# Unsplit float32 products over all tokens, and one joined up-projection of keys and values per pair of heads

## What was changed

All products over all tokens take the float32 data as loaded: one product in place of three, no `whi`, `wlo`, x_hi and x_lo. The space of `whi` goes to the ring of weight buffers (8 to 13 units of 512 KB over all partitions), and a further buffer of 3 units takes the place of x_lo until the compression's products begin. The scaling of x by its gains moves to VectorE. The up-projections of keys and values of a pair, two tiles of 256 columns with both token halves in one bank each, become one tile of 512 columns with one bank per half; ScalarE empties both parts. Three units of the compression's products move in front of the pair's query product.

```diff
 UNIT = 1024
-RAW_COLS = 8 * UNIT
-HI_COLS = 5 * UNIT
-HI_LATE = 2 * UNIT
+RAW_COLS = 13 * UNIT
...
+ROOM_KB = (None, 72, 32, 0, 116, 36, 56, 108, 18)
 LOAD_UNITS = 2
...
-    lat_turns = [sc.fill(t.last, LAT_TURN + c // 2, "turn_lat_kv", "split", [("ckv", c), ("ckv", c + 1)], c=c, of=scaled) for c in range(0, RANK // P, 2)]
+    lat_turns = [sc.fill(t.last, LAT_TURN + c // 2, "turn_lat_kv", ("act", "dve")[c // 2], [("ckv", c), ("ckv", c + 1)], c=c, of=scaled) for c in range(0, RANK // P, 2)]
...
-            even, odd = (p % 2,), (1 - p % 2,)
-            uk = Tile("ckv", [("mla_w_uk", 2 * p * MLA_NOPE, 2 * MLA_NOPE)], RANK // P, 4, even)
-            uv = Tile("ckv", [("mla_w_uv", 2 * p * DV, 2 * DV)], RANK // P, 4, odd)
-            uq = Tile("cq", [("mla_w_uq", 2 * p * DK, 2 * DK)], RANK // P, 2, even)
+            kv_up = Tile("ckv", [("mla_w_uk", 2 * p * MLA_NOPE, 2 * MLA_NOPE), ("mla_w_uv", 2 * p * DV, 2 * DV)], RANK // P, 2, (0, 1))
+            uq = Tile("cq", [("mla_w_uq", 2 * p * DK, 2 * DK)], RANK // P, 2, (p % 2,))
             pr = {"p": p, "before": pairs[-1] if pairs else None}
             pairs.append(pr)
-            phase1 += uk.units
+            phase1 += kv_up.units
         elif slot > PAIRS:
             phase1 += left[:1]
             del left[:1]
         if one:
             one["turn_q"] = sc.fill(phase1[-1], 0, "turn_q", "act", which="mla", p=one["p"], of=one["q_norm"], old=jobs[-1] if jobs else None)
+        if slot < PAIRS:
+            pr["done_uk"] = sc.empty(kv_up, "done_uk", "act", pair=pr)
+            pr["flat"] = flats["v"]
+            pr["k_norm"] = sc.add(kv_up.last, UK_LATER, Step("mla_k_norm", ("k_rstd", "k_scaled", "k_roped"), pair=pr, shared=shared_key), dve=1)
         if two:
             sc.add(phase1[-1], 0, two["job"]["values"], act=D_O)
         if slot < PAIRS:
-            pr["done_uk"] = sc.empty(uk, "done_uk", "act", later=UK_LATER, pair=pr)
-            phase1 += uv.units
-            pr["done_uv"] = sc.empty(uv, "done_uv", "dve", pair=pr)
-            pr["flat"] = flats["v"]
-            pr["k_norm"] = sc.add(uk.last, UK_LATER, Step("mla_k_norm", ("k_rstd", "k_scaled", "k_roped"), pair=pr, shared=shared_key), dve=1)
+            pr["done_uv"] = sc.empty(kv_up, "done_uv", "act", pair=pr)
         elif one:
             phase1 += left[:2]
             del left[:2]
         if one:
             one["job"] = scores("mla", one["p"], phase1[-1], 0, q=one["turn_q"], k=one["turn_k"], pair=one)
         if slot < PAIRS:
-            phase1 += uq.units
+            phase1 += left[:CMP_AHEAD_OF_Q] + uq.units
+            del left[:CMP_AHEAD_OF_Q]
             pr["done_q"] = sc.empty(uq, "done_q", "own", which="mla", p=p, pair=pr, gates=False)
             pr["q_norm"] = sc.add(uq.last, MQ_NORM, Step("q_norm", ("q_roped", "q_ready"), which="mla", p=p, of=pr["done_q"]))
-        count = CMP_A_SLOT if slot <= PAIRS else len(left)
+        count = CMP_A_SLOT - CMP_AHEAD_OF_Q * (slot < PAIRS) if slot <= PAIRS else len(left)
         phase1 += left[:count]
         del left[:count]
-    mla_uk_last = uv.last
+    mla_uk_last = kv_up.last
...
+    x_done = [(x_squares[-1], "x_sq"), (x_steps[-1], "x_own")]
...
@@ -681,10 +650,10 @@
         [(3 * UNIT, *x_done)],
         [(2 * UNIT,)],
         [(UNIT, (sc.x_means, "x_meant"))],
-        [(HI_LATE, (mla_uk_last, "used")), (HI_COLS - HI_LATE, (kv_units[-1], "used"))],
+        [(3 * UNIT,)],
     ]
 
-    sc.room_ends = {5: vc_last, 6: kc_last, 7: gate_last}
...
-            def split_hi(s, u):
-                if u["opens"]:
-                    act.wait_ge(loaded[u["load"].n % SLOTS], 16 * (u["load"].n // SLOTS + 1))
-                before = sc.hi_place[u][1]
-                if before:
-                    act.wait_ge(sem["used"], s.past(before, "used"))
-                copy(hi_of(u), raw_of(u, raw)).then_inc(sem["hi"], 1)
...
                     nc.scalar.drain()
-                    copy(km[:, :, :, 0:MLA_NOPE], b.rearrange("p (t h n) -> p t h n", t=TT, h=2))
-                    for n in range(2 * TT):
-                        ins = squares(waste_mla, b[:, n * MLA_NOPE:(n + 1) * MLA_NOPE], ms_k[:, GROUPS, n:n + 1], n, scale=DK ** -0.5)
+                    for t in range(TT):
+                        b = ps[s["tile"].banks[t]][:, 0:2 * MLA_NOPE]
+                        copy(km[:, t, :, 0:MLA_NOPE], b.rearrange("p (h n) -> p h n", h=2))
+                        for n in range(2):
+                            ins = squares(waste_mla, b[:, n * MLA_NOPE:(n + 1) * MLA_NOPE], ms_k[:, GROUPS, 2 * t + n:2 * t + n + 1], 2 * t + n, scale=DK ** -0.5)
+                    ins.then_inc(sem["free_act"], 1)
+                elif k == "done_uv":
+                    pr = s["pair"]
+                    act.wait_ge(sem["used"], s.past(s["tile"].last, "used"))
+                    if pr["p"] >= 2:
+
+                        act.wait_ge(sem["valued"], s.past(pr["before"]["before"]["job"]["values"], "valued"))
+                    act.wait_ge(sem["flat_made"], s.past(pr["flat"], "flat_made"))
+                    for t in range(TT):
+                        b = ps[s["tile"].banks[t]][:, 2 * MLA_NOPE:].rearrange("p (h n) -> p h n", h=2)
+                        ins = copy(v_m[:, pr["p"] % 2, t, :, :], b)
                     ins.then_inc(sem["free_act"], 1)
                 elif k == "done_q":
                     b = ps[s["tile"].banks[0]]
...
-            def split_lo(s, u):
-                dve.wait_ge(sem["hi"], u.at["hi"])
-                nc.vector.tensor_tensor(raw_of(u, wlo), raw_of(u, raw), hi_of(u).bitcast(F32), ALU.subtract).then_inc(sem["lo"], 1)
...
+                    if s["q"] == 0:
+                        dve.wait_ge(gcols_in, 16)
+                    dve.wait_ge(x_in[s["q"]], 16)
+                    nc.vector.tensor_tensor(xT[:, q, :], x_raw[:, q, 0:SEQ], gcols[:, q].unsqueeze(2).to_broadcast([P, PIECE, SEQ]),
+                                            ALU.mult).then_inc(sem["x_all"], 1)
+                    nc.vector.tensor_tensor(xS[:, q, :], x_raw[:, q, SEQ:], gcols[:, q].unsqueeze(2).to_broadcast([P, PIECE, OWN]),
+                                            ALU.mult).then_inc(sem["x_own"], 1)
...
-                elif k == "done_uv":
-                    pr = s["pair"]
-                    dve.wait_ge(sem["used"], s.past(s["tile"].last, "used"))
-                    if pr["p"] >= 2:
-
-                        dve.wait_ge(sem["valued"], s.past(pr["before"]["before"]["job"]["values"], "valued"))
-                    dve.wait_ge(sem["flat_made"], s.past(pr["flat"], "flat_made"))
-                    b = ps[s["tile"].banks[0]][:, :].rearrange("p (t h n) -> p t h n", t=TT, h=2)
-                    nc.vector.tensor_copy(v_m[:, pr["p"] % 2, :, :, :], b).then_inc(sem["free_dve"], 1)
...
                 k = s.kind
-                if k == "x_piece":
-                    q = quarter(s["q"])
-                    if s["q"] == 0:
-                        pool.wait_ge(gcols_in, 16)
-                    pool.wait_ge(x_in[s["q"]], 16)
-                    nc.gpsimd.tensor_tensor(xS[:, q, :], x_raw[:, q, SEQ:], gcols[:, q].unsqueeze(2).to_broadcast([P, PIECE, OWN]),
-                                            ALU.mult).then_inc(sem["x_own"], 1)
...
-                            x_hi, x_lo = (x[:, c0 + c, t * P:(t + 1) * P] for x in WIDE[lhs])
+                            x = WIDE[lhs][:, c0 + c, t * P:(t + 1) * P]
                             dst = ps[tile.banks[0]][:, t * width:(t + 1) * width] if shared else ps[tile.banks[t]][:, 0:width]
-
-                            nc.tensor.matmul(dst, x_hi, w_hi, start=first and not (shared and t), stop=False, skip_group_check=shared)
-                            nc.tensor.matmul(dst, x_hi, w_lo, start=False, stop=False, skip_group_check=shared)
-                            ins = nc.tensor.matmul(dst, x_lo, w_hi, start=False, stop=last, skip_group_check=shared)
+                            ins = nc.tensor.matmul(dst, x, w, start=first and not (shared and t), stop=last, skip_group_check=shared)
                     elif lhs in ("hk", "hv"):
...
-                    if s["tile"].plain:
-                        if s["opens"]:
-                            pe.wait_ge(loaded[s["load"].n % SLOTS], 16 * (s["load"].n // SLOTS + 1))
-                    else:
-                        pe.wait_ge(sem["lo"], s.at["lo"])
+                    if s["opens"]:
+                        pe.wait_ge(loaded[s["load"].n % SLOTS], 16 * (s["load"].n // SLOTS + 1))
                     products(s).then_inc(sem["used"], 1)
```

More of the change, by code:

```diff
@@ L17 @@
 F32 = mybir.dt.float32
-F32R = mybir.dt.float32r
 BF16 = mybir.dt.bfloat16
@@ L44 @@
 BOTH = LO_ROW + CROWS
-SPLIT = ("x", "ckv")
 FK_CHUNKS = CMP_LEN * DK // P
@@ L74 @@
 UNIT = 1024
-RAW_COLS = 8 * UNIT
-HI_COLS = 5 * UNIT
-HI_LATE = 2 * UNIT
+RAW_COLS = 13 * UNIT
 CELL = 128
 KEYS = 3
-ROOM_KB = (None, 72, 32, 0, 116, 36, 56, 108)
+ROOM_KB = (None, 72, 32, 0, 116, 36, 56, 108, 18)
```

(109 more changed lines are left out.)

1 line of the change is left out of this document (removed).

## What the kernel has to compute

```python
xn = rmsnorm(x, attn_norm_g)
proj = xn @ w_in                                   # (256, 2048) @ (2048, 12144)
(cq, ckv, kr, q_nsa, kc, vc, ks, vs, kw, vw, g_nsa, g_merge) = jnp.split(proj, offsets, axis=-1)
q = rmsnorm(cq, mla_q_lat_g) @ mla_w_uq            # 16 heads of 192
ckv = rmsnorm(ckv, mla_kv_lat_g)
k_nope, v = ckv @ mla_w_uk, ckv @ mla_w_uv         # (256, 512) @ (512, 2048) each
y_mla = causal_attention(q, [k_nope, kr], v) @ w_proj_mla
y_nsa = (g0 * compressed + g1 * selected + g2 * window) @ w_proj_nsa
h = x + (sig(g_mla) * y_mla + sig(g_nsa) * y_nsa) @ w_out
out = h + (silu(hn @ w_ffn_gate) * (hn @ w_ffn_up)) @ w_ffn_down     # hn = rmsnorm(h, ffn_norm_g)
```

## The kernel as it stood

| What | Value |
|---|---|
| time, median of 4 runs | 967.69 us (958.13 to 978.61; the four: 958.36, 958.13, 977.01, 978.61) |
| profiled execution: its own time | 961.55 us |
| its span on the slowest core | 959.7 us |
| busy: TensorE, VectorE, ScalarE, GpSimd | 810.9 (84%), 274.9 (29%), 246.3 (26%), 98.1 us (10%) |
| moved by DMA | 312.59 MB, mean 326 GB/s, the weights' queue 97.1% of 16 engines' span |
| granted TensorE clock | 0.994 to 1.0 of full speed on every core |
| split products over all tokens (each of three parts) | x128 of 512 columns, x160 of 384, x32 of 448, x128 of 256 |
| TensorE's idle time in front of them | 5.3 us (x), 1.0 us (latents), most of it for VectorE's `wlo` |
| loads of w_half (last stages): issue to landing | 34 us; of w_shared (the stages before) 12 to 17 us |

### Its profile

How to read it: one execution, slowest core, us unless ns; L and a number is a source line. 1 busy time by engine, 2 the same in 40 slices (tenths; PEclk the granted TensorE clock), 3 DMA queues, 4 the chain that set the end, 5 groups by cost and what they waited for, 6 DMA issues and landing times.

```text
span 959.7 us, 10788 instructions; the slowest of 8 cores (952.3 to 959.7 us)
## 1 busy us (share of the span) xinstructions
PE 810.9 (84%) x4186; PEld 434.0 (45%) x4186; DVE 274.9 (29%) x556; ACT 246.3 (26%) x545; POOL 98.1 (10%) x191
## 2 busy tenths in 40 slices
PE   7899999999999999999999998666566666666666
PEld 5666667667766557686455432111111111111211
DVE  6426325342422344744443221111111110011000
ACT  7423232443432334443243211100000000000000
POOL 2210001411000432343000000000000000000000
PEclk9999999999999999999999999999999999999999
DMA  9989999999999999999999999999999999999995
GB/s 266 318 268 327 286 331 333 339 331 339 345 308 340 311 336 339 320 337 334 327 336 331 340 336 338 344 324 343 341 336 332 340 342 332 334 344 340 334 338 188
DMA packets 49978, 312.59 MB, mean 326 GB/s; under 512 B 5700, under 2 KB 5829, under 8 KB 20552
## 3 DMA queue, kind: packets, MB, share of 16 engines
q1 hardware_dynamic: 49696, 311.36, 97.1%
q10 hardware_dynamic: 232, 0.56, 0.2%
HBM read 311.63 MB, written 0.26 MB: 325 GB/s over the span
## 4 chain that ended last, share of the span: by engine, by line
PE 53%; DMA 40%; issue 3%; POOLq 1%; DVE 1%; ACT 1%; POOL 1%; DVEq 0%; SPq 0%; ACTq 0%
DMA more_raw<-w_half 24%; PE ps L1654 22%; DMA raw<-w_half 10%; PE ps L1644 8%; PE ps L1646 7%; PE ps L1645 7%; DMA whi_raw<-w_half 4%; PE ps L1772 3%; PE ps L1626 3%; PE ps L1809 2%; DMA more_raw<-w_shared 2%; POOLq L1478 1%; POOL xS L1513 1%; PE ps L1715 0%; PE ps L1685 0%
## 5 line engine op out<-in xcount | busy, mean ns | idle before, releaser
L1654 PE MATMUL ps<-more_raw,hS 128*64 128x512 f32 x416 | 101.5, 608 | 58.6 <-DMA more_raw<-w_half 55.7
L1644 PE MATMUL ps<-whi,xT_hi 128*128 128x384 f32 (+2 forms) x320 | 118.8, 371 | 5.3 <-DVE wlo L1190 4.2
L1646 PE MATMUL ps<-whi,xT_lo 128*128 128x384 f32 (+2 forms) x320 | 115.9, 362 | 0.0
L942 ACT ACTIVATE tmp<-ps 64x512 f32<-64x512 f32 (+2 forms) x71 | 33.4, 470 | 281.2 <-PE ps L1654 280.7
L1654 PEld LDWEIGHTS ps<-more_raw,hS 128*64 128x64 f32 x416 | 26.7, 136 | 127.5 <-DMA more_raw<-w_half 69.1
L1654 PE MATMUL ps<-raw,hS 128*64 128x512 f32 x192 | 48.8, 630 | 27.6 <-DMA raw<-w_half 27.6
L1644 PEld LDWEIGHTS ps<-whi,xT_hi 128*128 128x128 f32 x320 | 60.0, 188 | 26.1 <-issue 11.3
L1190 DVE TENSOR_TENSOR more_wlo<-more_raw,whi 128x768 fp32r<-128x768 f32 (+2 forms) x48 | 50.6, 1088 | 72.1 <-ACT whi L942 71.9
L1190 DVE TENSOR_TENSOR wlo<-raw,whi 128x1024 fp32r<-128x1024 f32 (+3 forms) x52 | 50.9, 1010 | 48.4 <-ACT whi L942 48.1
L1645 PE MATMUL ps<-more_wlo,xT_hi 128*128 128x384 f32 (+2 forms) x176 | 63.0, 358 | 0.0
L1646 PEld LDWEIGHTS ps<-whi,xT_lo 128*128 128x128 f32 x320 | 60.1, 188 | 6.2
(11 more groups left out here) (272 smaller groups left out, 1083.2 us busy)
## 6 DMA issues: line engine op xcount, KB each, us to landing
more_raw<-w_half SPq DMA_DIRECT2D x74, 1024.0 KB, 33.9
raw<-w_shared SPq DMA_DIRECT2D x52, 1024.0 KB, 14.5
more_raw<-w_shared SPq DMA_DIRECT2D x45, 1024.0 KB, 15.4
raw<-w_half SPq DMA_DIRECT2D x34, 1024.0 KB, 34.1
more_raw<-w_shared SPq DMA_DIRECT2D x29, 768.0 KB, 12.3
raw<-w_shared SPq DMA_DIRECT2D x24, 768.0 KB, 12.6
whi_raw<-w_half SPq DMA_DIRECT2D x17, 1024.0 KB, 34.2
whi_raw<-w_shared SPq DMA_DIRECT2D x7, 1024.0 KB, 17.3
```

The costliest lines, as they stand in the source:

```text
L942: return nc.scalar.activation(dst, src, ACT.Copy, **kw)
L1644: nc.tensor.matmul(dst, x_hi, w_hi, start=first and not (shared and t), stop=False, skip_group_check=shared)
L1646: ins = nc.tensor.matmul(dst, x_lo, w_hi, start=False, stop=last, skip_group_check=shared)
L1654: ins = nc.tensor.matmul(dst, x, w_hi, start=c0 + c < 2, stop=c0 + c >= tile.chunks - 2, skip_group_check=True)
```

## Timing with the edit

The kernel now needs 7.1% more time.

The changed kernel takes 1028.04 us (median of 7 runs; the kernel before 975.64 us, median of 10). Run against run it is slower by 7.05%: ratio 1.0705, 95% interval 1.0673 to 1.0737. In some executions of either kernel pairs of cores are granted a clock of 0.81 for about 160 us, the ratio sets the changed kernel with such cores (1024.5 to 1028 us) against the kernel before without (957.3 to 959.6 us), and the one recorded execution of the changed kernel in which no core lost its clock took 999.84 us, 4.3% more than the like executions before.

What follows compares the result with a forecast made beforehand. TensorE was taken to bound the kernel up to about 578 us, the weight stream alone afterwards. That point moves to 578 + 75 - 9 + 4 = 648 us; 648 + 374 - 40 + 8 = 990 us, range 971 to 1007 us.

Steps and rivals of the forecast that it cites:

- the clock: Ahead of the last stage: no term of its own; the forecast's product times carry no allowance for a lowered clock.
- the stream's head start: After 648 us: the stream, needing 374 us, is ahead by what full buffers hold, counted as 40 us off.
- The price of a product: Projections and up-projections: an unsplit product takes 0.92 us, 0.22 us more than three split ones, adding 61 and 14 us.
- Splits and evictions: Before the last stage: 9 us off for removed splits and the start, 4 us added for waits on ScalarE's evictions.
- forecast of 648 us for the start of the last stage: The point at 578 us, from which the stream alone sets the chain, moves to 578 + 75 - 9 + 4 = 648 us.

## Review

### Why the prediction missed the time

The forecast was slower, 990 us, 971 to 1007 us. Slower was right, and so was the main reason, that an unsplit product takes TensorE longer than three split ones; the time was 1028 us. Four sizes in the sum were wrong, and the two that carried it out of its range are the clock and the stream's head start.

**The main cause: TensorE's time for the products over all tokens.** One unsplit float32 product of 512 columns takes 0.86 us on a core at full clock, the three split ones that it replaces 0.70 us, and this part of the kernel had no slack: TensorE was busy for 94.93 of 96 us before and is for 96.00 after. With the products unsplit, the larger buffers, and the tiles and evictions as before, the kernel took 1024.65 us; with the tiles joined alone and all products split, 959.5 us where every core kept its clock, some 6 us more than the kernel before; with a quarter of the products left out of the changed kernel it took 955.58 us, 1.6% less than the kernel before beside it; and a fourth split product in the kernel before, with nothing else changed, made it 7.4% slower. On cores that kept their clock this cause is worth about 43 us (944 to 953 us before and 989 to 996 us with the products unsplit, on the same chip). The Trainium skill, "FP8 and Floating Point Precision", section "TensorE Precision Notes", says that true float32 takes four passes through the array. By that rule, and with the 0.233 us between two split products of 512 columns as one pass, an estimate is 0.93 us; the trace's 0.86 us is 3.7 such passes, and so agrees roughly.

**The first step that failed: the clock.** The sum took the granted clock as 1.0 throughout. In the profiled execution of the changed kernel it was 0.81 on all eight cores from 12 to about 171 us, at a time when TensorE is the limit. In one execution of the kernel with the products alone unsplit, a core with 0.81 in that stretch ended at 1020.3 us and one with 1.00 at 992.2 us: 28 us, close to 0.19 x 159 = 30 us. Those 28 us on top of the 992 to 999 us at which the changed kernel's cores at full clock ended are what was measured, since the slowest core counts. A hint stood in the times before, two near 958 and two near 978 us, and was not priced.

The falls are not new with the change. They come by pairs of cores (0 and 1, 2 and 3, ...). In 7 executions of the kernel before on one chip 9 of 28 pairs had a mean clock below 0.98, and most of these cores ended at 965 to 974 us instead of 944 to 953 us; with the products unsplit 7 of 16 pairs in the same call, with only the tiles joined and the products split 10 of 20, in the changed kernel 27 of 48 in 12 executions. So a fall costs about 20 us before the change and 28 us after; that the change makes falls more frequent is not shown, since the split products had as many in the kernel with joined tiles. 11 of the 12 executions of the changed kernel had at least one. Like against like, 958 becomes 999.84 us without falls (4.3%), and 977 us (the median of the six longer times before) becomes 1028.04 us with them (5.2%).

**The price of a product was too high.** 0.92 us was the distance from one score product to the next one of another shape; in a row of its own kind it is 0.86 us. The products thus add 276 x 0.16 + 64 x 0.16 = 54 us and not 75 us.

**Splits and evictions.** 9 us of TensorE's waiting were to go, and 10.8 us of TensorE's idle time up to 432 us became 2.2 us. ScalarE's eviction was to cost 4 us of waits; none are there. 54 - 9 = 45 us is what the first w_out product shows (569.1 us before, 614.5 us with the products unsplit and the tiles as before, on cores at full clock), where 70 us were forecast.

**The second step that failed: the stream's head start.** The forecast gave back 40 us after that point, as if full buffers put the stream ahead from nothing. It was ahead already. Bytes moved until the first w_out product, before and after, on the slowest core of each profile:

```profile
DMA packets 32110, 185.46 MB, mean 324 GB/s; under 512 B 3694, under 2 KB 3823, under 8 KB 18034
...
DMA packets 32420, 187.66 MB, mean 292 GB/s; under 512 B 3730, under 2 KB 3859, under 8 KB 18070
```

The 2.2 MB between them are 7 us of stream, and between this point and the end the changed kernel made up 70.9 - 65.7 = 5 us (cores at full clock, with the products unsplit and the tiles as before, 45.4 - 36.7 = 9 us). In the kernel before the space of `whi` was itself a load buffer well ahead of w_out (18 loads, issued from 313.0 to 525.3 us):

```profile
L930 SPq DMA_DIRECT2D whi_raw<-w_shared x18: 327/600/1361, 313.0 to 525.3; - x18
```

So the space that the change frees was new to the stream only ahead of 313 us. That a transfer takes 34 us from issue to landing told of a long queue later on, and nothing of how far ahead the stream stood at this point.

**Added up.** The errors ahead of the first w_out product are 25 us one way (21 of the products' price, 4 of the evictions), the clock is 28 us and the head start 31 to 35 us the other: 990 - 25 + 28 + 35 = 1028 us. The clock alone would have taken the forecast to 1018 us and the head start alone to 1021 us or more, each out of the range. That the forecast of 648 us for the start of the last stage is met in the profiled execution (650.12 us) is luck, as the 25 us and the clock's 28 us cancel there. That cores at full clock ended at 992 to 999 us, close to the 990 us of the forecast, is luck too: there the 25 us and the head start's 31 us cancel.

**What stays open:** what makes the clock fall. Ten gaps of 0.86 us in TensorE's first 45 us did not prevent it (1031.37 us), twenty put it off to about 76 us in the one profiled execution (1048.69 us), and the kernel before with a fourth split product, on another chip, had short falls from 12 to 24 us on. The Trainium skill, "TensorE: Matmul & The Clock Gate", section "Seeing it yourself", names a peak-current limiter that takes a whole die to 13/16 of 2.4 GHz and holds it there while the load lasts. The level agrees with the trace (0.81).
```profile
171.00:372.00 201.00, 201.00 (x705) 95.11 (x704) 18.37 (x56) 26.26 (x76) 21.16 (x49) 1.00 0.88 281
```

### What to carry to other kernels

Price the products on the engine that bounds the stage before trading three cheap ones for one dear one: fewer instructions that take this engine longer are a loss wherever it has no slack, however much work the change takes off engines that were a quarter busy. Take the price of a product from a row of equal ones, not from its distance to a neighbour of another shape. Where the times of a kernel lie in two groups, look at the clock of each core, and price a change for both: whatever adds time to a stretch that TensorE bounds is dearer on the cores that lose their clock there. How far ahead a stream stands is read from the bytes it has moved by the same point of the work in both kernels, and not from how long a transfer takes to land.

### What the runs showed of the hardware

- The unsplit float32 product has two records of 0.43 us each for 512 columns with weights on all 128 columns; with 64 rows of tokens and both halves of the columns in use, two such products together take 0.91 us (four records between 470.40 and 471.31 us in the kernel before), half as much each.
- The clock falls by pairs of cores, to 0.81, for about 160 us (12 to 171 us and, on cores 0 and 1 a second time, 615 to 773 us in the changed kernel; 76 to about 235 us with twenty gaps). That is so in the changed kernel's own profile and on the chip on which the unsplit products alone and the gaps were tried. On the chip on which a quarter of the products was left out, and a fourth one added, all cores have shorter falls, at a mean clock of 0.95 to 0.98, and the times of the kernel before lie between 969.55 and 972.58 us.
- What a fall costs depends on where it comes. About 20 us for a core of the kernel before and 28 us for one with unsplit products, when it comes at the start; 12 us when it came at 534 to 692 us, two thirds of it ahead of the first w_out product (1011.8 against 999.6 us for cores 6 and 0 with ten gaps); nothing to be seen when it came at 615 to 773 us, mostly in the stage that the stream bounds (cores 0 and 1 of the changed kernel ended at 1024.0 and 1022.0 us, the others at 1021.5 to 1025.4 us). Where the falls of the kernel before lie is not recorded, only their mean clocks.
